# Constant-matrix products in TensorE's idle stretches: a DeltaNet, Conformer and mixture-of-experts layer on one core

## The chip, the core and the metric

The kernel runs on one core of a Trainium2 chip. The metric is the device time of one execution in microseconds. TensorE multiplies matrices, VectorE and ScalarE work elementwise, GpSimd fills constants, SyncE issues almost all transfers. The profile calls them PE, DVE, ACT, POOL and SP, and PE's weight loads PEld.

## The reference

One layer on 256 tokens, with 16 learned tokens ahead of them, width 1024, all in float32:

```
h = concat(meta, x)                                  # 272 x 1024
hn = rms_norm(h);  proj = hn @ w_in                  # q, k, v, alpha, beta, out-gate, GLU
branch A: short conv, SiLU, gated delta rule in chunks, gated norm, @ w_dn_out
branch B: GLU, 31-tap conv, LayerNorm, swish, @ w_conv_out
h += (sigmoid(gA) * yA + sigmoid(gB) * yB) @ w_out
hn = rms_norm(h);  logits = hn @ w_router + b        # 32 experts
top 4 per token, softmax over them
h += sum over the chosen experts of gate * expert(hn) # clamped SwiGLU, 1024 -> 2 x 1024 -> 1024
out = rms_norm(h)[16:]
```

## The kernel before

The program is one block per engine, written out by hand: each engine runs its list in order and waits on semaphores. Nothing reorders the work; the order of TensorE is the order of the calls in the TensorE block (lines 671 to 1046).

**Front.** GpSimd writes constants, first `ones`, a 128x128 matrix in the tile `early` (line 446), and last the identity that TensorE's transposes need (lines 450 and 451). TensorE waits for the identity and for the rows of parameters that the DMAs bring (lines 676 and 677), turns these rows in two transposes (678, 679), then waits until x is normed (the semaphore `x_normed`) and turns the 272 tokens in 24 transposes, three for each of eight column tiles (687). ScalarE and VectorE take turns in copying the eight results to `hnT`, and when all are there the first input projection begins: `project(i)` is eight matmuls of 128x272 that accumulate one tile of 128 columns (line 699, issued through the helper `mm` at line 674). Float32 matmuls stand in the trace as two instructions each, so `project` has 16, and most groups of the trace have line 674.

**Middle.** Projections, the delta rule and the convolution branch follow; the weights of `project` come in groups of 2 MB, each group loaded when the group two before it has been used (lines 372 to 376).

**Router chain.** `out_tile` (line 907) makes the four tiles of `y @ w_out`. For each of two token tiles VectorE and ScalarE norm the rows, `turn_router(t)` turns them in eight transposes (917), and `logits(t)` makes the 32 router logits with eight matmuls of 128x32 (924). VectorE then finds the top four and builds the masks; TensorE counts tokens per expert with a triangular matrix and `ones` (941 to 947), VectorE makes one-hot matrices of places, and `gather(0)` collects expert 0's tokens with 16 matmuls (950).

**Experts.** Each expert has slots for 64 tokens: `gate_up` (32 matmuls of 512 columns), `turn_gu`, the next expert's `gather`, and `down` (16 matmuls). Two sets of gate/up weights (8 MB each) and one of down weights (4 MB) are kept. SyncE's queue reloads a quarter of a set when TensorE has finished with that quarter:

```
sp.wait_ge(s_lg, NT)
load_gate_up(1, 1, 3)
for e in range(2, E):
    next_gate_up(e, e)      # each quarter: after gate_up of expert e-2 has used it
    next_down(e - 1, e - 1) # each quarter: after down of expert e-2 has used it
```

The first line waits for both logits; the queue works in order, so a quarter that isn't free holds up all behind it. One further block of tokens, for an expert with more than 64, runs after the 32 experts. Last come the final norm and the stores.

Of the kernel before, what the change touches and what calls it, by code (L numbers as in the profile page):

```python
# [21 lines left out]
P = 128  # L22
# [43 lines left out]
def build(nc, x, meta_tokens, norm_mix_g, w_in, conv_qkv_w, a_log, dt_bias, dn_norm_g, w_dn_out,  # L66
# [3 lines left out]
    with ExitStack() as ctx:  # L70
# [3 lines left out]
        def sem(name):  # L74
            return ctx.enter_context(nc.semaphore(name))
# [97 lines left out]
        ones, tri, tris = early[:, 0:P], early[:, P:2 * P], early[:, 2 * P:3 * P]  # L173
# [23 lines left out]
        pb = [psum[:, i, :] for i in range(8)]  # L197
# [12 lines left out]
        s_pool, s_const = sem("pool_step"), sem("consts_made")  # L210
# [71 lines left out]
        def turned(t, k):  # L282

            return pb[6 * t + k // 4][:, (k % 4) * P:(k % 4 + 1) * P]
# [28 lines left out]
        def mix_group(g):  # L313

            s = mix_w[g % 2] if g != 12 else ring[:, KT * GU + 2 * KT * TOK:KT * GU + 2 * KT * TOK + KT * 512]
            if g < 6:
                c0 = [0, HW_, 2 * HW_, 3 * HW_ + 2 * H + HW_ + 512, 3 * HW_ + 2 * H + HW_, 3 * HW_ + 2 * H][g]
                src = w_in[0][:, c0:c0 + 512].rearrange("(k p) n -> p k n", p=P)
            elif g < 10:
                src = w_merge[0][:, (g - 6) * 512:(g - 5) * 512].rearrange("(k p) n -> p k n", p=P)  # L320
            elif g < 12:
                src = (w_conv_out if g == 10 else w_dn_out)[0].rearrange("(k p) n -> p k n", p=P)
                return src, s.rearrange("p (k n) -> p k n", k=4)
            else:
                src = w_out[0][:, (g - 12) * 512:(g - 11) * 512].rearrange("(k p) n -> p k n", p=P)
            if g == 13:
                s = mix_w[0]
            return src, s.rearrange("p (k n) -> p k n", k=KT)
# [343 lines left out]
        def _(pe):  # L672
            def mm(o, l, r, a=True, z=True, **kw):
                return nc.tensor.matmul(o, l, r, start=a, stop=z, **kw)  # L674

            pe.wait_ge(s_const, 4)
            pe.wait_ge(s_rows, 16 * 11)
            nc.tensor.transpose(pb[0][:, 0:N_COLS], rowsA[0:N_COLS, :], ident[0:N_COLS, 0:N_COLS]).then_inc(s_ptr, 1)
            nc.tensor.transpose(pb[1][:, 0:WIDE * CT], rowsB[0:WIDE * CT, :], ident[0:WIDE * CT, 0:WIDE * CT]).then_inc(s_ptr, 1)

            pe.wait_ge(s_cols, 2)
            for k in range(KT):
                if k == 0:
# [95 lines left out]
            for u in (1, 2):  # L779
                n, c0 = UNITS[u]  # L780
# [16 lines left out]
            for l in range(N_LVL):  # L797
                pe.wait_ge(s_lyv, solved)
                for u in lvl_units[l]:
                    n, _ = UNITS[u]  # L800
# [4 lines left out]
                for u in lvl_units[l]:  # L805
                    n, _ = UNITS[u]
# [78 lines left out]
            _, wc = mix_group(10)  # L885
# [13 lines left out]
            _, wd = mix_group(11)  # L899
# [17 lines left out]
            def turn_router(t):  # L917

                pe.wait_ge(s_r4, t + 1)
                for k in range(KT):  # L920
                    last = nc.tensor.transpose(turned(t, k), hN[:, t, k * P:(k + 1) * P], ident[:, :])
                last.then_inc(s_r5, 1)

            def logits(t):
                pe.wait_ge(s_wr, 16)
                pe.wait_ge(s_r6, 4 * (t + 1))
                pe.wait_ge(s_hv, KT // 2 + t + 1)
                for k in range(KT):
                    last = mm(pb[2 + 2 * t][:, 0:E], hn2T[:, k, t * P:(t + 1) * P], wr[:, k, :], k == 0, k == KT - 1)
                last.then_inc(s_lg, 1)  # L930
# [5 lines left out]
            out_tile(1, 1)  # L936
            logits(0)
            turn_router(1)
            logits(1)

            pe.wait_ge(s_msk, 4)
            mm(pb[0][:, 0:E], tris[:, :], msk[:, 0, :])
# [2 lines left out]
            for t in range(NT):  # L945
                last = mm(pb[3][0:E, 0:P], msk[:, t, :], ones[:, :], t == 0, t == NT - 1)
            last.then_inc(s_pos, 1)


            def gather(S, n):  # L950
# [626 lines left out]
```

## Time and profile before

| | us |
|---|---|
| median of 3 runs | 1342.17 |
| the three runs | 1342.48, 1336.53, 1342.17 |
| the profiled execution | 1342.0 |
| its span, first to last instruction | 1340.3 |
| outside the span | 1.7 |
| TensorE busy | 1252.5 (93%) |
| TensorE weight loads | 676.4 (50%) |
| VectorE busy | 460.3 (34%) |
| ScalarE busy | 147.5 (11%) |
| mean granted TensorE clock | 0.978 |
| moved from and to HBM | 449.03 MB, mean 335 GB/s |

Shares of busy time are means over stages with different limits: the first 340 us are the layer's mixer and router, the rest are 33 passes of the expert loop, which read nearly all the weights. The granted clock is given as a share of full speed: 1.00 is 2.4 GHz, 0.50 is 1.2 GHz; it has only these two levels here, and a value between them is a mean over a stretch in which it changed. A matmul's duration in the trace reaches to the end of its pipeline, so the pace of a stream is read from the time that a row of them takes together, not from the mean of one.

### The profile page before, as it was taken

The numbers are of one execution on the slowest core, as the hardware profiler recorded it, in microseconds if no ns is written. First come the engines' busy times: TensorE is split into PE (matmuls) and PEld (weight loads), VectorE is DVE, ScalarE is ACT, GpSimd is POOL, SyncE is SP. The second block draws the span as 40 slices with busy tenths as digits, with TensorE's granted clock in tenths as the row PEclk, the third lists the DMA queues.
The fourth block names the chain that finished last, engine by engine and source line by source line (L and its number), as shares of the span: only waits on it lengthen the run. The fifth ranks groups of instructions, "written<-read, shape, count | busy, mean of one in ns | idle before, by whom it ended". The sixth has DMA issues, their size and how long they took to land.

```text
span 1340.3 us, 14962 instructions
## 1 busy us (share of the span) xinstructions
PE 1252.5 (93%) x6484; PEld 676.4 (50%) x6484; DVE 460.3 (34%) x962; ACT 147.5 (11%) x275; POOL 7.6 (1%) x27
## 2 busy tenths in 40 slices
PE   6999999997999999999999999999999999999996
PEld 4888888874544444544444443333333344333333
DVE  2675885443332222332222223222222233222223
ACT  2233001302100000100000000000000000000001
POOL 2000000000000000000000000000000000000000
PEclk9989889998899999999999999999999999999999
DMA  5331112496799999999999999999999999999990
GB/s 176 126 126 64 63 64 83 153 396 245 294 382 404 416 416 416 417 418 418 416 418 418 416 417 416 417 417 418 418 417 417 417 417 417 416 418 417 418 366 34
DMA packets 89218, 449.03 MB, mean 335 GB/s; under 512 B 7169, under 2 KB 7402, under 8 KB 55322
## 3 DMA queue, kind: packets, MB, share of 16 engines
q1 hardware_dynamic: 89010, 447.90, 82.9%
q8 instruction: 54, 0.88, 0.3%
q10 hardware_dynamic: 136, 0.10, 0.1%
q14 instruction: 18, 0.15, 0.0%
HBM read 446.93 MB, written 1.05 MB: 334 GB/s over the span
## 4 chain that ended last, share of the span: by engine, by line
PE 52%; DMA 37%; SPq 6%; DVE 3%; ACT 1%; issue 1%; DVEq 0%; ACTq 0%
PE psum L674 50%; DMA ring<-in_w_down 36%; SPq L357 6%; PE psum L977 1%; PE psum L687 1%; DVE ring L1319 0%; DMA acc<-in_x 0%; PE psum L959 0%; ACT work L634 0%; DVE ring L1180 0%; DVE acc L1476 0%; ACT ring L484 0%; DVE acc L1549 0%; DVE ring L1176 0%; DVE ring L1312 0%
## 5 line engine op out<-in xcount | busy, mean ns | idle before, releaser
L674 PE MATMUL psum<-ring,work 128*64 128x512 f32 (+1 forms) x3192 | 704.8, 594 | 49.2 <-DMA ring<-in_w_down 24.1
L674 PEld LDWEIGHTS psum<-ring,work 128*64 128x64 f32 (+1 forms) x3192 | 243.6, 137 | 487.7 <-issue 386.8
L674 PE MATMUL psum<-work 128*128 128x64 f32 (+3 forms) x1744 | 247.4, 331 | 6.6 <-DVE work L1276 2.9
L1451 DVE COPY work<-psum 128x512 f32<-128x512 f32 x33 | 22.8, 692 | 637.6 <-PE psum L674 637.6
L674 PE MATMUL psum<-ring 128*128 128x256 f32 (+7 forms) x1016 | 235.0, 389 | 4.9 <-DVE ring L1312 2.7
L674 PEld LDWEIGHTS psum<-work 128*128 128x128 f32 (+3 forms) x1744 | 189.5, 191 | 42.7 <-issue 29.6
L674 PEld LDWEIGHTS psum<-ring 128*128 128x128 f32 (+1 forms) x1016 | 184.7, 198 | 49.1 <-issue 18.6
L1476 DVE TENSOR_TENSOR acc<-acc,psum 128x1024 f32<-128x1024 f32 x66 | 80.4, 1218 | 21.1 <-PE psum L674 21.1
L630 ACT ACTIVATE work<-psum 128x512 f32<-128x512 f32 x33 | 19.7, 597 | 435.4 <-PE psum L674 435.4
L642 ACT ACTIVATE work<-psum 128x512 f32<-128x512 f32 x33 | 19.7, 597 | 287.8 <-PE psum L674 287.8
L1248 DVE SCALAR_TENSOR_TENSOR ring<-ring,dwc 128x256 f32<-128x256 f32 x120 | 50.1, 479 | 0.8
L1458 DVE TENSOR_TENSOR work<-psum,tab 128x512 f32<-128x512 f32 x64 | 41.0, 683 | 1.2 <-PE psum L977 1.2
L977 PEld LDWEIGHTS psum<-ident,work 128*128 128x128 f32 x264 | 28.3, 141 | 26.0 <-ACT work L630 26.0
L1447 DVE TENSOR_TENSOR work<-psum,cols 128x512 f32<-128x512 f32 x34 | 23.5, 692 | 49.5 <-PE psum L674 49.5
L977 PE MATMUL psum<-ident,work 128*128 128x128 f32 x264 | 36.0, 279 | 0.9 <-DVE work L1451 0.9
L638 ACT ACTIVATE work<-work 128x512 f32<-128x512 f32 x33 | 20.8, 631 | 110.0 <-DVE work L1461 110.0
L1470 DVE TENSOR_TENSOR work<-work 128x512 f32<-128x512 f32 x33 | 22.8, 692 | 1.1
L634 ACT ACTIVATE work<-psum 128x256 f32<-128x256 f32 x34 | 13.1, 384 | 91.5 <-PE psum L959 91.5
L1466 DVE SCALAR_TENSOR_TENSOR work<-work 128x512 f32<-128x512 f32 x33 | 22.5, 681 | 0.0
L1442 DVE TENSOR_SCALAR work<-iota,tab 128x128 f32<-128x128 f32 x64 | 21.9, 341 | 0.0
L959 PEld LDWEIGHTS psum<-ident,work 128*128 128x128 f32 x68 | 7.1, 145 | 24.3 <-issue 24.3
L1090 DVE SCALAR_TENSOR_TENSOR ring<-psum,cols,ring 128x271 f32<-128x271 f32 (+2 forms) x36 | 17.9, 498 | 1.3
(205 smaller groups left out, 348.8 us busy)
## 6 DMA issues: line engine op xcount, KB each, us to landing
ring<-in_w_gate_up SPq DMA_DIRECT2D x132, 2048.0 KB, 23.5
ring<-in_w_down SPq DMA_DIRECT2D x132, 1024.0 KB, 24.7
ring<-in_w_in SPq DMA_DIRECT2D x6, 2048.0 KB, 8.4
ring<-in_w_merge SPq DMA_DIRECT2D x4, 2048.0 KB, 8.3
ring<-in_w_out SPq DMA_DIRECT2D x2, 2048.0 KB, 10.1
ring<-in_w_conv_out SPq DMA_DIRECT2D x1, 2048.0 KB, 8.3
ring<-in_w_dn_out SPq DMA_DIRECT2D x1, 2048.0 KB, 8.6
acc<-in_x SPq DMA_DIRECT2D x1, 1024.0 KB, 5.4
```

Of the source, the lines that this page charges most:

```text
L357: sp.dma_start(dst, src).then_inc(s_dn[q], 16)
L638: nc.scalar.activation(sg[:, :, :], tS[:, :, 0, :], ACT.Sigmoid, scale=1.702).then_inc(S["sig"][0], 1)
L674: return nc.tensor.matmul(o, l, r, start=a, stop=z, **kw)
L977: last = nc.tensor.transpose(pb[2 + f // 4][:, (f % 4) * P:(f % 4 + 1) * P], gu_s[:, f * P:(f + 1) * P], ident[:, :])
L1248: ins = V.scalar_tensor_tensor(out=ucT[:, c, :], in0=src, scalar=w, in1=ucT[:, c, :], op0=ALU.mult, op1=ALU.add)
L1442: V.tensor_scalar(og[:, t, :].rearrange("p (a s) -> p a s", a=2), row.unsqueeze(1).to_broadcast([P, 2, SLOTS]), slot, gate, ALU.is_equal, ...
L1447: V.tensor_tensor(dst, pb[4].rearrange("p (k s) -> p k s", k=KT), gain, ALU.mult).then_inc(S["xg"][0], 1)
L1451: V.tensor_copy(gu_s[:, 512:1024], pb[1]).then_inc(S["ev"][0], 1)
L1458: V.tensor_tensor(tS[:, f, :, :], pb[2 + b].rearrange("p (f g s) -> p f g s", f=FT // 2, g=2), bias[:, f, :].unsqueeze(3).to_broadcast([P, ...
L1466: V.scalar_tensor_tensor(out=hid[:, :, :], in0=tS[:, :, 1, :], scalar=1.0, in1=tS[:, :, 0, :], op0=ALU.add, op1=ALU.mult).then_inc(S["a"][ ...
L1470: V.tensor_tensor(hid[:, :, :], hid[:, :, :], sg[:, :, :], ALU.mult).then_inc(S["hid"][0], 1)
L1476: V.tensor_tensor(a, a, psum[:, 6:8, :], ALU.add).then_inc(S["add"][0], 1)
```

## The change

A helper `keep_warm(count, n, bank)` issues `count` matmuls of `ones` with `ones` (repeated to n columns) into a PSUM bank that nothing reads. It is called in five places: nine of 256 columns ahead of the parameter transposes, as soon as `ones` is written; seven behind them, ahead of the wait for the normed x; three ahead of `logits(1)`; five behind `logits(1)`, ahead of the wait for the masks; and five behind the counts, ahead of `gather(0)`. Nothing is removed.

```
+            def keep_warm(count, n, bank):
+
+                for _ in range(count):
+                    mm(pb[bank][:, 0:n], ones, ones[:, :].unsqueeze(1).to_broadcast([P, n // P, P]) if n > P else ones)
+
+            pe.wait_ge(s_const, 1)
+            keep_warm(9, 2 * P, 7)
             pe.wait_ge(s_const, 4)
             pe.wait_ge(s_rows, 16 * 11)
             nc.tensor.transpose(pb[0][:, 0:N_COLS], rowsA[0:N_COLS, :], ident[0:N_COLS, 0:N_COLS]).then_inc(s_ptr, 1)
             nc.tensor.transpose(pb[1][:, 0:WIDE * CT], rowsB[0:WIDE * CT, :], ident[0:WIDE * CT, 0:WIDE * CT]).then_inc(s_ptr, 1)
 
+            keep_warm(7, 2 * P, 7)
             pe.wait_ge(s_cols, 2)
...
             logits(0)
             turn_router(1)
+            keep_warm(3, 2 * P, 5)
             logits(1)
+            keep_warm(5, 2 * P, 5)
 
             pe.wait_ge(s_msk, 4)
             mm(pb[0][:, 0:E], tris[:, :], msk[:, 0, :])
...
                 last = mm(pb[3][0:E, 0:P], msk[:, t, :], ones[:, :], t == 0, t == NT - 1)
             last.then_inc(s_pos, 1)
+            keep_warm(5, 2 * P, 5)
```

At the start of TensorE's list stood the two parameter transposes (lines 678 and 679) and the input transposes; a matmul counts once here, where the trace has two instructions:

```order
L671 UNCONDITIONAL_BRANCH
L678 MATMUL psum<-ident,ring 128x109
L679 MATMUL psum<-ident,ring 128x124
L687 MATMUL psum<-ident,ring 128x16
L687 MATMUL psum<-ident,ring 128x128 x2
```

Now, with the transposes at lines 685, 686 and 695 of the changed file:

```order
L671 UNCONDITIONAL_BRANCH
L674 MATMUL psum<-early 128x256 x9
L685 MATMUL psum<-ident,ring 128x109
L686 MATMUL psum<-ident,ring 128x124
L674 MATMUL psum<-early 128x256 x7
L695 MATMUL psum<-ident,ring 128x16
L695 MATMUL psum<-ident,ring 128x128 x2
```

Nine products of `early` (the tile that holds `ones`) stand ahead of the parameter transposes and seven behind them; the input transposes keep their place behind both.

In TensorE's list of the router chain, from the second `turn_router` (lines 921 before and 929 now) to `gate_up` of expert 0 (64x512):

```order
-L921 MATMUL psum<-ident,work 128x128 x8
+L929 MATMUL psum<-ident,work 128x128 x8
+L674 MATMUL psum<-early 128x256 x3
 L674 MATMUL psum<-ring 128x32 x8
+L674 MATMUL psum<-early 128x256 x5
 L674 MATMUL psum<-msk,early 128x32 x3
 L674 MATMUL psum<-early,msk 32x128 x2
-L674 MATMUL psum<-work 128x64 x16
-L959 MATMUL psum<-ident,work 128x128 x2
-L1035 MATMUL psum<-ident,gat 32x128 x2
+L674 MATMUL psum<-early 128x256 x5
+L674 MATMUL psum<-work 128x64 x16
```

Three products stand ahead of the second logits, five ahead of the counts (128x32 and 32x128 from `msk`) and five ahead of the gather (128x64), which with all behind it keeps its order.

## Rows read from the trace of the kernel before

**Rows 1.** The chain that ended last, by engine, and its first long transfer wait.
```profile
PE 52%; DMA 37%; SPq 6%; DVE 3%; ACT 1%; issue 1%; DVEq 0%; ACTq 0%
...
697.19 23.87 DMA ring<-in_w_down
```

**Rows 2.** Stretches: from:to us, length, PE busy (instructions), PEclk, DMA share, GB/s.
```profile
340.50:350.00 9.50, 9.50 (x36) 0.65 0.01 6
350.00:370.50 20.50, 17.68 (x97) 0.93 1.00 407
400.00:700.00 300.00, 292.01 (x1526) 1.00 1.02 416
700.00:1285.00 585.00, 548.04 (x2823) 1.00 1.02 417
```

**Rows 3.** Timeline of the front: start, length, engine, line, operation [idle before].
```profile
0.81 0.20 POOL L446 MEMSET early<- 128x128 f32 x1 [0.29 <-POOLq L1567]
...
8.38 0.41 PE L678 MATMUL psum<-ident,ring 109*128 109x109 f32 x1 [8.38 <-DMA ring<-in_conv_dw_w]
...
12.43 6.71 PE L687 MATMUL psum<-ident,ring 16*128 16x16 f32 x24 [3.43 <-DVE ring L1075]
...
13.40 0.49 ACT L493 ACTIVATE ring<-psum,cols 128x272 f32<-128x272 f32 x1 [3.47 <-PE psum L687]
...
14.25 0.50 DVE L1079 TENSOR_SCALAR ring<-psum,cols 128x272 f32<-128x272 f32 x1 [1.97 <-PE psum L687]
```

**Rows 4.** Stretches of the front, TensorE alone, columns as in rows 2.
```profile
19.77:22.77 3.00, 3.00 (x7) 1.00 0.21 25
23.00:26.00 3.00, 3.00 (x15) 1.00 0.00 0
75.00:81.00 6.00, 6.00 (x15) 0.51 0.47 178
```

**Rows 5.** Timeline of TensorE in the router chain, columns as in rows 3.
```profile
310.63 1.04 PE L921 MATMUL psum<-ident,work 128*128 128x128 f32 x8
...
318.38 1.75 PEld L674 LDWEIGHTS psum<-ring 128*128 128x128 f32 x15 [0.24 <-issue]
...
321.58 1.09 PE L921 MATMUL psum<-ident,work 128*128 128x128 f32 x8 [1.34 <-DVE work L1351]
324.31 3.60 PE L674 MATMUL psum<-ring 128*128 128x32 f32 x16 [1.63 <-DVE ring L1355]
330.12 1.49 PE L674 MATMUL psum<-msk,early 128*128 128x32 f32 x6 [2.22 <-DVE msk L1376]
331.54 1.06 PE L674 MATMUL psum<-early,msk 128*32 128x128 f32 x4
334.27 7.09 PE L674 MATMUL psum<-work 128*128 128x64 f32 x32 [1.66 <-DVE work L1442]
...
343.55 15.71 PE L674 MATMUL psum<-ring,work 128*64 128x512 f32 x64
...
361.06 3.68 PE L674 MATMUL psum<-work 128*128 128x64 f32 x32
```

**Rows 6.** Stretches of the router chain and expert 0, columns as in rows 2.
```profile
323.30:334.20 10.90, 6.08 (x26) 0.50 1.01 413
334.30:341.30 7.00, 7.00 (x33) 0.50 0.90 370
343.60:347.00 3.40, 3.40 (x9) 0.50 0.00 0
347.20:359.00 11.80, 11.80 (x58) 1.00 0.76 297
367.70:371.00 3.30, 3.30 (x10) 0.50 0.91 367
```

**Rows 7.** 128x256 products by form, 162.8 to 166.2 us (half clock) and 275 to 285.
```profile
L674 PE MATMUL psum<-ring 128*128 128x256 f32 x8 | 3.6, 626 | 0.0
...
L674 PE MATMUL psum<-ring 128*128 128x256 f32 x48 | 10.5, 379 | 0.0
```

More of the change, by code:

```diff
@@ L674, in mm, with keep_warm @@
                 return nc.tensor.matmul(o, l, r, start=a, stop=z, **kw)
+            def keep_warm(count, n, bank):
+                for _ in range(count):
+                    mm(pb[bank][:, 0:n], ones, ones[:, :].unsqueeze(1).to_broadcast([P, n // P, P]) if n > P else ones)
+            pe.wait_ge(s_const, 1)
+            keep_warm(9, 2 * P, 7)
             pe.wait_ge(s_const, 4)
@@ L679, in _ @@
             nc.tensor.transpose(pb[1][:, 0:WIDE * CT], rowsB[0:WIDE * CT, :], ident[0:WIDE * CT, 0:WIDE * CT]).then_inc(s_ptr, 1)
+            keep_warm(7, 2 * P, 7)
             pe.wait_ge(s_cols, 2)
@@ L938, in _ @@
             turn_router(1)
+            keep_warm(3, 2 * P, 5)
             logits(1)
+            keep_warm(5, 2 * P, 5)
             pe.wait_ge(s_msk, 4)
@@ L947, in _ @@
             last.then_inc(s_pos, 1)
+            keep_warm(5, 2 * P, 5)
             def gather(S, n):
```

## The prediction, written before the changed kernel was run

> **What bounds the kernel now.** I read the chain that ended last first. Half of the span is TensorE's products and over a third is waiting for transfers of w_down [rows 1]. In order of time the two don't alternate: the first long wait of this kind, 23.87 us for a piece of w_down, stands at 697 [rows 1], ahead of it the chain is almost all TensorE, and behind it one such wait follows another. So the end is set by the stream of expert weights. Whether earlier work can move that end is read from the transfers' share by stretch: from 400 to 1285 us the 16 engines are full (416 to 417 GB/s), and so they are from 350 to 370, but in the 9.5 us from 340.5 to 350 they move next to nothing, a share of 0.01 [rows 2]. In that gap the queue waits for TensorE: the next gate/up weights may be loaded only when expert 0's gate/up products have read the old ones, and these begin at 343.55 [rows 5]. From 350 on the stream hardly pauses. So every microsecond by which expert 0's products come earlier is a microsecond at the end, until those 9.5 us are used up; and what the front of the kernel gains moves everything behind it, the loads too, since they are released by TensorE's progress. TensorE bounds the front itself: the chain goes through it from 12.43 on.
>
> Then I looked for TensorE running below its clock. At the start the clock column reads 1.00, but the products show otherwise: 7 from 19.77 to 22.77, against 15 in the 3.0 us from 23 on [rows 4], so the first 3 us ran at the lower level, 1.2 GHz. In the router chain the column itself says it: 0.50 from 323.3 to 343.5 and on to about 347, and again from 367.7 to 371 [rows 6]. Ahead of the first fall TensorE had run 16 narrow products (logits of the first token tile; their weight loads are the row at 318.38), been idle for 1.3 us and made 8 transposes [rows 5]; the clock came back after 3.5 us of unbroken gate/up products. The 7.09 us of gather in between, busy throughout, did not bring it back.
>
> **The change, front.** The first nine fillers are 18 instructions of 128x256. At half clock 8 of that shape take 3.6 us, 0.45 each; at full clock 48 take 10.5, 0.22 each [rows 7]. They can start when the ones are written, at about 1.1 [rows 3], and would end at 9.2 if the clock never rose. It came back 3.1 us after the first products began in [rows 4], and took nearly 6 us in the slowest case, 75 to 81 [rows 4]; so the fillers end between about 7 and 8.2, ahead of the parameter rows that TensorE waits for until 8.38 [rows 3]. Cost nothing; even at 9.2 the two parameter transposes would only be 0.8 us late, and nothing needs them before 12.43. The next seven (14 instructions) start at 9.0 and take 3.1 us at full clock: done at 12.1, just ahead of the first input transposes at 12.43. At half clock they take 6.3, end at 15.3, and cost 2.9.
>
> The gain: 24 transposes take 6.71 us now [rows 3]; at full clock 8 of them take 1.04 [rows 5], 24 would take 3.1, a gain of 3.6. ScalarE and VectorE empty the eight tiles in turn, 0.49 and 0.50 us each [rows 3], 2 us for either, so they keep up. I take 3.4, since the clock may sink before the last ones. After them the clock is open: these transposes alone did not raise it in this run, so it probably falls during them, and the first projection starts low again. That costs now 3.1 us at half, 1.55; a slow return of 6 us would cost 3.0, none at all 0. The returns in [rows 4, 6] took 3.1, 3.3, 3.5 and nearly 6 us, 4.0 on average, which makes the change 0.4 for the worse (bounds 1.55 better, 1.4 worse). **Front: 3.0 us gained**, bounds 5.2 gained to 2.9 lost.
>
> Here a rule bears. "TensorE: Matmul & The Clock Gate" of the Trainium skill, section "Part 4: PE-mode transpose", says that transposes do not count as activity for the clock and that the full clock doesn't engage for them, with about 275 ns each in a kernel. That they don't raise the clock, this trace bears out; that they don't use it, it does not: 0.13 us each at clock 1.00 against 0.28 at the start. By the whole rule the front would lose the 0.4 and gain nothing.
>
> **The change, router.** All of it lies on the path. Before it: second transposes until 322.67, logits 324.31 to 327.9, masks on VectorE until 330.12, counts until 332.6, one-hots until 334.27, gather until 341.36, small products until 343.55, then gate/up [rows 5]. The three waits that the fillers get are 1.6, 2.2 and 1.7 us. Six instructions take 1.3 at full clock and 2.7 at half; ten take 2.2 or 4.5. So at full clock the first two fit and the third costs 0.5; at half they cost 1.1, 2.3 and 2.8, and hold up the logits, the counts and the gather queued behind them, which VectorE and the next load (released by the logits) wait for.
>
> What a full clock is worth: logits 3.60 to 1.75 (the first tile's row), 1.85; counts 2.5 to about 1.3, 1.2; gather 7.09 to 3.68 (the row at 361.06), 3.4; the small products 2.2 to 1.4, 0.8, below which VectorE's and ScalarE's copies hold them; and 1.75 in the first 3.5 us of gate/up.
>
> Which of them come depends on where the clock falls and returns. The work ahead of the first filler is unchanged, so I expect the fall near 323 as now. Then the first filler costs 1.1 and the second 2.3; but the second is 4.5 us of unbroken wide products, longer than the usual return (3.1 to 3.5 us), so the clock should be back at its end. Sum: +1.1 +2.3 -1.2 +0.5 -3.4 -0.8 -1.75 = 3.25 gained. Expert 0's down products now run 3.3 us at half clock [rows 6], worth 1.65; with other timing that may or may not recur, and no later expert shows it. I take half, 0.8 gained, bounds 1.65 each way.
>
> **Sum:** 1342.0 (profiled execution) - 3.0 - 3.25 - 0.8 = 1334.95; the median of the runs is 0.17 above that execution: **1335.0 us**. This case's own range is 1332 to 1338.
>
> **Rivals.** (1) *The clock holds.* If the first filler comes in time, nothing falls: -1.85 -1.2 +0.5 -3.4 -0.8 -1.75 = 8.5 gained, within the 9.5 that the transfers' gap allows; with the front and 0.8, 1330. For it: the fall at 323 came only after 4.9 us of thin work, and the filler starts before it. Against: at most 0.6 us before it. (2) *The fillers run at half clock and never raise it* (the other side). The gather's 7 us show that a busy engine isn't enough, and the second and third filler are separated by 2.2 us of waiting and 2.5 of counts. Then +1.1 +2.3 +2.8 = 6.2 lost ahead of gather, nothing won; less the front's 3.0, 1345.3. It decides at the second filler: if the clock is not back by the counts, the third costs as well. (3) *It returns only in the third filler:* 6.2 - 3.4 - 0.8 - 1.75, 0.25 lost, with the front 1339.3. (4) *The front gives nothing or costs:* transposes as slow as before (by the rule above) or the second filler at half clock: 0.4 to 2.9 lost there, with the router's 4.05 gained 1338.4 to 1340.9. (5) *The weight stream hides it*, and the change doesn't shorten anything: 1342; against it speaks the empty stretch from 340.5 to 350.
>
> **How the numbers follow.** Forecast 0.35, rival 1 0.25, rival 2 0.13, rival 3 0.12, rival 4 0.10, rival 5 0.05. The range 1329 to 1345 takes in rivals 3 to 5 whole and most of 1 and 2. A measurement tells about 0.5% from no change, so faster means below 1335.5: all of rival 1 and over half of the forecast, with a little of the others, 0.48. Slower means above 1348.9: rival 2 when the front fails with it, 0.06. The same: 0.46.
>
> **What would show it.** Right: the input transposes in 3 to 4 us from about 12.4 and the first projection at 16 to 17; gather in about 3.7 us; gate/up of expert 0 ahead of 341 (front included) and at clock 1.00 from its first product; the transfers' empty stretch down from 9.5 us to under 6. Wrong: transposes still 6.7 us long, or begun at 15; clock 0.50 through the third filler and the gather; fillers of 4 us each and gate/up later than 343.

## The result and the profile after

| kernel | median us | runs | lowest to highest |
|---|---|---|---|
| before | 1337.74 | 6 | 1336.53 to 1342.48 |
| with the fillers | 1330.15 | 6 | 1328.29 to 1331.95 |

The ratio is 0.9929, 95% interval 0.9914 to 0.9944: 7.6 us less by the medians. The profiled executions are 12.3 us apart (1342.0 and 1329.7; spans 1340.3 and 1328.0), since the one of before was among its slowest runs. The chain that ended last, from the profile with the fillers, by engine: its shares have hardly moved from [rows 1], the end is still the stream of weights.

```profile
PE 52%; DMA 38%; SPq 5%; DVE 3%; ACT 1%; issue 1%; DVEq 0%; ACTq 0%
```

TensorE's timeline of the front in the changed kernel (start, length, engine, line, operation), to be read against [rows 3]:

```profile
1.06 7.15 PE L674 MATMUL psum<-early 128*128 128x256 f32 x18 [1.06 <-POOL eps L448]
8.46 0.28 PE L685 MATMUL psum<-ident,ring 109*128 109x109 f32 x1 [0.24 <-DMA ring<-in_conv_dw_w]
8.58 0.27 PE L686 MATMUL psum<-ident,ring 124*128 124x124 f32 x1
8.69 3.19 PE L674 MATMUL psum<-early 128*128 128x256 f32 x14
12.58 4.28 PE L695 MATMUL psum<-ident,ring 16*128 16x16 f32 x24 [0.71 <-DVE ring L1086]
17.50 16.54 PE L674 MATMUL psum<-ring 128*128 128x272 f32 x64 [0.64 <-ACT ring L493]
```

Both groups of fillers end in time. The 24 transposes take 4.28 us for 6.71, and the first projection begins at 17.50 for 19.77. It starts at half clock again, as the first row of the stretches below shows.

The router chain in the changed kernel, same view, to be read against [rows 5]:

```profile
319.45 1.09 PE L929 MATMUL psum<-ident,work 128*128 128x128 f32 x8 [1.34 <-DVE work L1362]
320.38 1.46 PE L674 MATMUL psum<-early 128*128 128x256 f32 x6
322.19 1.94 PE L674 MATMUL psum<-ring 128*128 128x32 f32 x16 [0.34 <-DVE ring L1366]
323.96 2.40 PE L674 MATMUL psum<-early 128*128 128x256 f32 x10
...
327.13 0.62 PE L674 MATMUL psum<-early,msk 128*32 128x128 f32 x4
327.68 2.42 PE L674 MATMUL psum<-early 128*128 128x256 f32 x10
329.94 3.68 PE L674 MATMUL psum<-work 128*128 128x64 f32 x32
...
334.78 13.96 PE L674 MATMUL psum<-ring,work 128*64 128x512 f32 x64
```

Stretches of the changed kernel (from:to, length, PE busy, PEclk, DMA share, GB/s), for [rows 2, 4, 6]:

```profile
17.50:20.80 3.30, 3.30 (x7) 0.50 0.90 105
...
319.50:323.80 4.30, 3.96 (x29) 1.00 0.98 412
323.90:330.00 6.10, 6.10 (x34) 1.00 1.03 418
330.00:334.00 4.00, 4.00 (x37) 1.00 1.04 419
...
338.00:340.00 2.00, 2.00 (x13) 1.00 0.50 131
...
356.40:360.00 3.60, 3.60 (x18) 1.00 1.02 420
```

The clock stays at 1.00 from the second transposes through the gather to expert 0's down products. Only the third filler makes anything wait. From the start of the second transposes to the end of expert 0's gate/up it takes 348.74 - 319.45 = 29.29 us; before it was 359.26 - 321.58 = 37.68 [rows 5], 8.39 more. I call this the router stage below. The transfers' empty 9.5 us have shrunk to 2 us at half rate, at 338.

Where the 12.3 us between the profiles come from: 2.13 ahead of the second transposes (321.58 to 319.45; between 72 and 218 us both profiles have 23.8 us at 0.50, so this is the front's), 8.39 in the router stage, and 1.7 behind it (981.0 us from the end of the stage to the end of the span before, 979.3 now), where the half clock of expert 0's down products [rows 6] has not come back.

### The profile page after: what moved, and what is told of

The parts are those of the page before. It is cut to its first block, busy times and chain, and to the rows that moved or that the text cites. A ratio compares the mean times of both kernels' runs of the same rounds, so it can differ in the third digit from the quotient of the medians.

```text
span 1328.0 us, 15078 instructions
## 1 busy us (share of the span) xinstructions
PE 1255.3 (95%) x6542; PEld 680.5 (51%) x6542; DVE 460.3 (35%) x962; ACT 147.3 (11%) x275; POOL 7.6 (1%) x27
## 4 chain that ended last, share of the span: by engine, by line
PE 52%; DMA 38%; SPq 5%; DVE 3%; ACT 1%; issue 1%; DVEq 0%; ACTq 0%
PE psum L674 50%; DMA ring<-in_w_down 38%; SPq L357 5%; PE psum L988 1%; DVE ring L1330 0%; DMA acc<-in_x 0%; ACT work L634 0%; PE psum L970 0%; PE psum L695 0%; DVE ring L1191 0%; DVE acc L1487 0%; ACT ring L484 0%; DVE acc L1560 0%; DVE ring L1187 0%; DVE ring L1323 0%
## 5 line engine op out<-in xcount | busy, mean ns | idle before, releaser
L674 PE MATMUL psum<-work 128*128 128x64 f32 (+3 forms) x1744 | 243.8, 329 | 5.0 <-DVE work L1287 2.9
L674 PEld LDWEIGHTS psum<-work 128*128 128x128 f32 (+3 forms) x1744 | 186.3, 188 | 40.6 <-issue 29.6
```

## The experiments

My theory after the result: the three wide products (of 256 columns) ahead of the second logits hold the clock, the fives behind them keep it for the counts and the gather (rival 1 of the prediction), and each microsecond so won passes to the end. The rivals: the front gives most of it; any two of the router's fillers would do; a busy engine is what counts; the first profile was a lucky one. All ratios are against runs of before on the same chip.

| kernel | median | ratio to before (95%) | router stage |
|---|---|---|---|
| before again | 1339.69 | 0.9995 (0.9981 to 1.0010) | 37.63 |
| front only | 1338.13 | 0.9987 (0.9971 to 1.0003) | 37.68 |
| router only | 1334.59 | 0.9948 (0.9926 to 0.9971) | 29.27 |
| without the first router filler | 1331.85 | 0.9948 (0.9927 to 0.9968) | 31.90 |
| first router filler alone | 1335.27 | 0.9960 (0.9947 to 0.9973) | 36.85 |
| narrow router fillers | 1340.01 | 1.0005 (0.9990 to 1.0021) | 43.27 |
| third filler of 25 | 1335.95 | 0.9976 (0.9962 to 0.9991) | 37.90 |
| the change again | 1331.68 | 0.9930 (0.9912 to 0.9947) | 29.26 |
| without the nine | 1330.18 | 0.9926 (0.9913 to 0.9939) | 29.26 |
| first tile among the transposes | 1327.63 | 0.9916 (0.9898 to 0.9933) | 29.27 |
| decay columns spread | 1327.88 | 0.9922 (0.9898 to 0.9945) | 29.28 |
| both rearrangements | 1322.47 | 0.9868 (0.9854 to 0.9883) | 29.26 |
| change, filler in expert 0 | 1324.31 | 0.9891 (0.9871 to 0.9910) | 29.26 |
| both, filler in expert 0 | 1322.89 | 0.9884 (0.9864 to 0.9905) | 29.26 |

**The kernel before, again.** No edit.

> The kernel before, unchanged, for a second profile. Its six runs lie at 1336.5 to 1338.0 (four) and at 1342.2 to 1342.5 (two), and the profile that the prediction was read from is of the slower kind (1342.0). Theory A: the two kinds differ in the granted clock, so a run near 1337 shows fewer microseconds at clock 0.50, about 5 us of time less, in the router chain (323 to 347) or in expert 0 (367.7 to 371). Theory B: they differ in the transfers: the same clock record, and a longer stretch of expert weights. If it is again near 1342, nothing is told apart.

The second profile is of a run of 1341.33 us, near the first's 1342.0, and its router stage is the same to 0.05 us, so this does not tell the two theories apart; the runs of before on that chip spread from 1336.28 to 1343.08.

**Front only.**

```
-            keep_warm(3, 2 * P, 5)
             logits(1)
-            keep_warm(5, 2 * P, 5)
...
-            keep_warm(5, 2 * P, 5)
```

> The nine and seven fillers at the front stay, the router's thirteen are out. Theory A (each part gives what the two profiles show: 2.2 us at the front, about 10 in the router chain and expert 0): input transposes 4.3 us long, first projection at 17.5, gather 7.1 us at clock 0.50 as before, and 2.2 us less than before, near 1335.5 with before at 1337.7. Rival: the front's gain is lost on the way, in a wait for weights: no change, within 0.5 us. Rival: most of the whole gain comes from the front: 1331 to 1332.

The median lies 2.8 below before's, but the interval takes in no change. Router stage and gather are those of before. The front gave less than expected in this profile: the clock is at 0.50 from 14.8 on, while the transposes run, so they take 5.42 us and not 4.3, and the first projection begins at 18.53. The first rival isn't excluded by the time; the second is.

**Router only.**

```
-            pe.wait_ge(s_const, 1)
-            keep_warm(9, 2 * P, 7)
...
-            keep_warm(7, 2 * P, 7)
```

> The router's fillers (three, five, five) stay, the front's are out. Theory A: the front as before (transposes 6.7 us, first projection at 19.8), the clock at 1.00 from the second transposes through the gather and gate/up of expert 0, gather 3.7 us, and 5.4 us less than before's median (the whole gain of 7.6 less the front's 2.2), near 1332.3. Rival (the fillers run at half clock in a good part of the runs, as the prediction had it): 1334 to 1336, with a spread over 4 us.

6.3 us by the medians. The stage has its full gain, the front is that of before (first projection at 19.81). The spread (1327.95 to 1336.44) is wide, as the rival had it, but in the profile not for its reason: the fillers ran at full clock, and the half clock lies behind the stage, in experts 0 and 1 (about 355 to 362 and 369 to 375).

**Without the first router filler.**

```
-            keep_warm(3, 2 * P, 5)
             logits(1)
```

> As the change, without the three fillers ahead of the second logits. Theory A (it is the first filler that keeps the clock from falling): the clock falls at about 321, logits at half clock (3.6 us), the second filler runs at half clock for 4.3 us, delays the counts by 2.1, and brings the clock back, gather at 3.7 us: 3 to 5 us over the change, 1333 to 1335. Rival (the first filler is idle work, the second and third alone keep the clock): within 1 us of the change's 1330.2.

Timeline and stretches of this kernel:

```profile
319.74 3.59 PE L674 MATMUL psum<-ring 128*128 128x32 f32 x16 [1.64 <-DVE ring L1365]
323.15 3.65 PE L674 MATMUL psum<-early 128*128 128x256 f32 x10
...
330.14 3.68 PE L674 MATMUL psum<-work 128*128 128x64 f32 x32
```

```profile
319.00:325.60 6.60, 5.86 (x22) 0.50 1.00 414
325.80:345.00 19.20, 19.20 (x115) 1.00 0.82 317
```

The clock falls at 319, logits take 3.59 us, and the second filler starts at half clock and brings it back before its end. This is the course that the prediction took for likeliest. The stage costs 2.6 us more than the change's. So the first filler is what prevents the fall; the second repairs it if it happens. The time alone would not say so: the median is 1.7 above the change's, for the 3 to 5 expected, and the intervals of the two overlap.

**First router filler alone.**

```
             logits(1)
-            keep_warm(5, 2 * P, 5)
...
-            keep_warm(5, 2 * P, 5)
```

> As the change, with only the three fillers ahead of the second logits in the router chain; the two fives are out. Theory A (each stretch of thin work needs its own): logits at full clock, then the clock falls during the masks or the counts (322 to 327) and the gather runs at half, 7.1 us, with the small products and the first 3.5 us of gate/up: 5 to 6 us later than the change's gate/up end, less the 0.5 that the third filler costs: near 1335. Rival (holding it once is enough): within 1 us of the change.

Its timeline:

```profile
321.15 1.46 PE L674 MATMUL psum<-early 128*128 128x256 f32 x6
322.95 1.94 PE L674 MATMUL psum<-ring 128*128 128x32 f32 x16 [0.34 <-DVE ring L1364]
327.11 1.49 PE L674 MATMUL psum<-msk,early 128*128 128x32 f32 x6 [2.22 <-DVE msk L1385]
...
331.25 7.09 PE L674 MATMUL psum<-work 128*128 128x64 f32 x32 [1.66 <-DVE work L1451]
```

As theory A had it: logits at full clock, then counts and gather at half. Of the 8.4 us only 0.8 are left in the stage, which ends 7.6 us later than the change's where 5 to 6 were expected. Of the 4.0 us by which this profile's span is below that of before, 1.35 lie ahead of the stage and 1.8 behind it, where the clock does not fall in expert 0. So one filler does not hold the clock through the whole chain. Whether the first two would hold it without the third was not tried.

**Narrow fillers.** The same time on TensorE with 32 columns; three, five and five become six, ten and ten.

```
+            def keep_busy(count, bank):
+                for _ in range(count):
+                    mm(pb[bank][:, 0:32], ones, ones[:, 0:32])
```

> As the change, with the router's 3, 5 and 5 fillers of 256 columns replaced by 6, 10 and 10 of 32 columns, which keep TensorE as long (0.109 us an instruction at full clock, 0.22 at half, by the router logits). Theory A (it is wide products, not a busy engine, that hold the clock): the clock falls at about 321, the fillers run at half clock and hold up logits, counts and gather by 1, 2 and 3 us, gather 7.1 us, gate/up of expert 0 about 6 us later than it would be without them: the router then loses 5 to 6 against before, the front gains 2: 3 to 4 us slower than before. Rival (a busy engine holds it): as the change, 7 to 10 us faster than before.

Stretches of this kernel, and its gather:

```profile
315.30:316.10 0.80, 0.80 (x10) 0.98 1.06 451
316.20:340.70 24.50, 24.50 (x114) 0.50 0.71 292
```

```profile
320.55 4.46 PE L674 MATMUL psum<-early 128*128 128x32 f32 x20
...
331.50 7.07 PE L674 MATMUL psum<-work 128*128 128x64 f32 x32
```

By the profile's count TensorE is busy without a break for 24.5 us, and the clock stays at 0.50 all through. The stage is 5.6 us longer than before, 14 longer than the change's. That is the price of the prediction's rival 2 (6.2), got by other means. By time it is the same as before, 3 to 4 us were expected; this profile has all that lies ahead of the stage 5.0 us earlier than the change's first (314.42 for 319.45), which the fillers can't explain; the last section comes back to it.

**A third filler of 25.**

```
             last.then_inc(s_pos, 1)
-            keep_warm(5, 2 * P, 5)
+            keep_warm(25, 2 * P, 5)
```

> As the change, with 25 fillers instead of five ahead of the first gather: 40 more instructions of 0.213 us, 8.5 us more ahead of expert 0. Theory A (each microsecond ahead of expert 0 is one at the end, since the weight stream waits for it): gate/up of expert 0 starts 8.5 us later than in the change, the transfers' empty stretch grows by about that, and the end is 8 to 8.5 us later than the change's: 1338 to 1339 where the change has 1330.2, 1 to 2 below before. Rival (the stream has slack that takes it up): gate/up later by 8.5, the end by 0 to 4 us only.

Stretches of this kernel:

```profile
320.00:340.00 20.00, 20.00 (x120) 1.00 0.83 337
340.00:345.00 5.00, 5.00 (x29) 1.00 0.00 0
345.00:350.00 5.00, 5.00 (x26) 1.00 0.79 287
```

The stage is 8.6 us longer than the change's, the transfers stop for over 5 us again, and what follows takes 981.3 us to the end of the span, not less than before's 981.0. So in this profile the delay goes to the end. By the medians it is 5.8, and by the ratios (0.9976 for 0.9929) some 6, which is less than the 8 expected; their intervals leave some 3 to 9, so it is the profile and not the time that puts the rival (0 to 4) out.

**The change again, and without the nine.**

```
-            pe.wait_ge(s_const, 1)
-            keep_warm(9, 2 * P, 7)
```

> The change itself once more, for a second profile and beside the three that follow. Theory A (the first router filler holds the clock): 1.00 from the second transposes to the end of expert 0's gate/up, as in the first profile, and 7 to 10 us less than before, near 1330. Rival (the first profile was a lucky one): a stretch of 0.50 between 318 and 345, and a gain under 6.

> As the change, without the nine fillers ahead of the parameter transposes; the seven behind them stay. Theory A: the seven start at about 9 at half clock, take 4.5 to 6 us instead of 3.2, and the input transposes begin 1 to 2.5 us later than 12.5, at full clock (4.3 us): the first projection at 18.5 to 19.5 against 17.5, and 1 to 2 us more than the change at the end. Rival (the prediction's bound): the transposes begin at 15 and run at half clock, first projection at 22, 4 us more than the change.

The change repeats: 0.9930, and the stage is 29.26. Its profiled run took 1334.5, though, 4.8 us more than the first one: more than all of that lies behind the stage, where the span has 986.4 us left instead of 979.3. Stretches of this second profile of the change:

```profile
73.20:76.50 3.30, 3.30 (x9) 0.50 1.00 383
...
353.10:359.80 6.70, 5.85 (x14) 0.50 0.81 310
359.90:366.60 6.70, 6.70 (x26) 1.00 1.01 382
366.80:373.40 6.60, 6.60 (x15) 0.50 0.73 284
```

Without the nine the seven fillers start at half clock and still bring it up (4.93 us for 3.19), the transposes begin at 13.56 and take 4.31, the first projection begins at 18.51. The change's second profile has it at 18.14, and the times of the two can't be told apart. The 1 to 2 us expected at the end do not show; what the nine are worth, these runs don't tell.

**First tile among the transposes; decay columns spread; both.** The first puts each of the first projection tile's eight products behind the transposes of two tiles later (the helper `first_tile` and the last two calls are left out here):

```
+                if k >= 2:
+                    first_tile(k - 2)
```

The second takes the 24 products of 8 columns out of their place ahead of the GLU gate's projection (the helper `decay_cols` and the lines taken out are left out here):

```
             for i in range(V0, GB0):
                 project(i)
+                if i < GB0 - 1:
+                    decay_cols(i - V0)
```

> As the change, with the eight products of the first projection tile put among the input transposes, each behind the transposes of two tiles later. Nothing is added. Theory A (the 24 transposes let the clock fall, and the wait for the last copies is 0.64 us): with a wide product in each group the clock stays at 1.00 through the front, and the second tile starts about 2 us earlier than in the change: 2 us less at the end. Rival (the copies on ScalarE and VectorE hold each group): TensorE waits among the transposes and nothing is gained, within 0.5 us.

> As the change, with the 24 products of 8 columns (the decay and beta columns), which now stand in a row ahead of the projection of the GLU gate and after which the clock is at 0.50 for 3.4 to 6.8 us in every profile, spread in three groups of eight behind three of the projections ahead. Nothing is added. Theory A: no clock of 0.50 between 70 and 80, 1.7 to 3.4 us less at the end than the change. Rival (the projections there are held by ScalarE's and VectorE's reading, or the same gap opens later in VectorE's chain at 110): the fall goes, the end doesn't move by more than 0.5.

> The change with both rearrangements: the first projection tile among the input transposes, and the decay columns in three groups behind projections. Theory A (they remove two different stretches of half clock, at 17 and at 72): the gains add up, 4 to 5 us less than the change, near 1325.5, ratio to before near 0.990. Rival (what one gives the other takes, since the later falls, near 155, 182 and 209, then last longer): no better than either alone, 1327.7.

Stretches of the kernel with the decay columns spread, and of the one with both:

```profile
68.00:80.00 12.00, 12.00 (x54) 1.00 0.46 156
```

```profile
12.00:30.00 18.00, 17.68 (x84) 1.00 0.53 133
60.00:80.00 20.00, 20.00 (x97) 1.00 0.30 106
300.00:345.00 45.00, 42.44 (x243) 1.00 0.92 363
```

Each removes its stretch of half clock and adds nothing; all three profiles with the first tile among the transposes show no fall ahead of 68 us. The medians are 2.3 to 4 us below the change's two (1330.15 and 1331.68), but the ratios, 0.9916 and 0.9922, have intervals that overlap the change's, so neither alone is told from it. Together they give 0.9868, 17.6 us less than before, and clear of the change's interval: by the ratios some 8 us less than the change, where 4 to 5 were expected. The profile shows where a surplus can come from: in the stretches of half clock between 150 and 220 us, which neither rearrangement touches, the clock is at 0.50 for 10.2 us here and for 17.0 in the change's first profile. The version with both and the filler below has 13.6 there, so this can't be counted on. This version beats both kernels.

**A filler in expert 0's wait for its down products**, in the change and in the version with both:

```
                 turn_pt(MAIN, n + 1)
+                if n == 0:
+                    keep_warm(4, 2 * P, 7)
```

> The change with four more fillers of 256 columns in expert 0, in the wait ahead of its down products (1.9 us, in which 8 instructions take 1.7 at full clock). The stretch from the end of expert 0's gate/up to the last instruction was 979.9 us where the clock held there and 987 where it fell twice (353 to 360, 367 to 374). Theory A (these falls are what spreads the change's runs over 8 us): no clock of 0.50 between 345 and 375, that stretch 980, the runs within 4 us, the median 1 to 2 us below the change's, near 1329.5. Rival (the end is not set there, the fall only goes along with late transfers): the same spread and median as the change, 1331.

> The best version so far with the same four fillers in expert 0. Theory A: its profile has a fall from 347.0 to 350.4 ahead of the down products, which costs 1 us (980.9 against 979.9); without it 0.5 to 1 us less, 1321.5 to 1322. Rival: with the stream of weights already at its full rate ahead of expert 0, nothing: 1322.5, within 0.3.

Stretch of the change with this filler:

```profile
345.00:375.00 30.00, 29.80 (x149) 1.00 1.01 402
```

No fall, 978.9 us from the end of the stage to the end of the span, and 0.9891. The interval (0.9871 to 0.9910) lies just below that of the change, 0.9912 to 0.9947; the runs spread over 4.5 us, where the change's two sets spread over 3.7 and 7.8, so a narrower spread is not shown. The median fell by more than the 1 to 2 us expected, and this profile reaches the router stage 5.2 us earlier than the change's first (314.30 for 319.45), so not all of the difference is the filler's; the last section shows where these 5.2 us come from. In the version with both the same filler gives nothing that can be told.

## Why the prediction was right or wrong

The measured time, 1330.15, lies in the range (1329 to 1345), below the likeliest case's own range (1332 to 1338). What happened was rival 1, "the clock holds", which I gave 0.25.

**The step that failed** is "the work ahead of the first filler is unchanged, so I expect the fall near 323 as now". It didn't fall. I had read the fall as settled by the thin work ahead of it, and counted 0.6 us of filler as too little; so the forecast's router sum put a half-clock filler, half-clock logits and a late return into the chain and came to 3.25 us gained, where the stage gained 8.39. Why so short a filler is enough, no run shows. All ten profiles of kernels with the three groups of router fillers, from more than one chip, keep 1.00 through the router stage; without the first one the clock falls (at 318.8, ahead of the logits), and without the other two it falls at 325.2. With the sum of rival 1 the stage gains 8.5; it gained 8.39. Its pieces came out near their prices: gather 3.68 as taken from the row at 361 [rows 5], logits 1.94 for 1.75, and 0.5 for the third filler, behind which the gather begins 2.2 us after the counts (327.75 to 329.94) and not 1.7. Fillers that run at half clock with no return were priced at 6.2; in the narrow kernel they cost 5.6.

**The front** was mis-sized: 2.3 us at the first projection, not 3.0, and between 1.2 (front only, 18.53) and 2.5 in other profiles with the same front. The term is the transposes' 3.4, and it was wrong twice. At full clock they took 4.28 us, not 3.3: I priced them by the eight router transposes of 128 rows (1.04), but a group here has one transpose of 16 rows and two of 128 and takes 0.53 at full clock, where three of the router's would take 0.39; why, the runs don't show. And the clock need not last: in six profiles it fell while the transposes ran, at about 15, and they took 4.96 to 5.43 us. The other term, the slow start of the first projection, was put at 0.4 worse; in the first profile it is 0.2 us longer at half clock (3.3 for 3.1), 0.1 worse. Its slowest case, read as nearly 6 us in [rows 4], was 6.8 (clock at 0.50 from 74.0 to 80.8). In two profiles the first projection starts at full clock, 12 products in 2.99 us. The transposes and the first projection in the change's second profile, and in the change with a filler in expert 0:

```profile
12.36 5.14 PE L695 MATMUL psum<-ident,ring 16*128 16x16 f32 x24 [0.66 <-DVE ring L1086]
18.14 7.16 PE L674 MATMUL psum<-ring 128*128 128x272 f32 x22 [0.64 <-issue]
```

```profile
12.35 4.28 PE L695 MATMUL psum<-ident,ring 16*128 16x16 f32 x24 [0.55 <-DVE ring L1088]
17.27 2.99 PE L674 MATMUL psum<-ring 128*128 128x272 f32 x12 [0.64 <-ACT ring L493]
```

The rule of the Trainium skill's page "TensorE: Matmul & The Clock Gate", section "Part 4: PE-mode transpose", that transposes don't count as activity for the clock, fits eight of the ten profiles in which fillers stand ahead of an unbroken row of them: the clock fell during the row or soon after it, but in two it did not. In its other half, that the full clock doesn't engage for transposes, the trace differs: their pace rose with the clock, 24 in 4.28 us against 6.71.

**The down products of expert 0**, 0.8 gained with bounds of 1.65 each way: the first profile gained the 1.7, the second lost 5.4 (986.4 against 981.0). The bounds were too narrow, since two falls of 6.7 us can follow each other there, the second one in expert 1's first products.

**That the end follows expert 0**, and that the transfers' gap is the limit, held: rival 5 is out by the change's own gain and by the profile with a third filler of 25. **The base** was high: I measured the sum from 1342.0, where the runs of before lie between 1336 and 1343. Rival 1 from there, with the sizes measured, gives the change's first profile; but its second profile is only 7.6 us below that of before (spans 1332.7 and 1340.3), and so are the medians. What two single profiles differ by is not the gain of the median run. So two agreements are luck: the forecast's gain (7.2 us) is near the 7.6 between the medians, though its router term was less than half of what the stage gained and its base too high; and rival 1's 1330 is the measured median, though from a base 4.4 us above before's median of 1337.74.

## What to carry to other kernels

Where a chain of small steps leaves TensorE thinly used, a few wide products of a constant can pay: here they stood in waits that would be there anyway, and the work behind them ran at full clock. Ahead of the fall the router's first two groups held nothing up; behind a fall the wide products brought the clock back too, but ran at half clock first (2.6 us without the first filler), and the first group alone did not hold it as far as the gather. Better than fillers is work of the kernel's own: wide products put among transposes, and narrow products spread among wide ones, gave some 8 us together by the ratios, part of which may be chance, with nothing added. Read the granted clock over all stages first, and don't price a step by a single profile when runs of the same kernel differ by 6 us.

## What was not expected of the hardware

A busy TensorE was not enough for the full clock: in the narrow kernel 24.5 us without a break of products and transposes of 32 to 128 columns stayed at 0.50, and the gather of before did so for 7 us.

The same code shows half-clock stretches of different lengths from run to run. In the middle of the layer, which the change doesn't touch, the stretch from 73 us lasts 3.3 us in the change's second profile and 6.8 in its first (here a row of the first), and falls in expert 0 come in some profiles and not in others.

```profile
72.00:78.80 6.80, 6.80 (x19) 0.50 0.55 208
```

The profiles together show what these stretches go along with. In eight of them the code ahead of the router stage is the change's. Where the clock is at 0.50 for 17 us there (narrow fillers; change, filler in expert 0) the stage starts at 314.42 and 314.30; with 24 to 27 us, in four profiles, it starts at 317.02 to 319.45; with 31, in two, at 320.23 and 320.31. This is where the 5.0 and 5.2 us noted above come from. Behind the stage, over all sixteen profiles, 978.9 to 980.0 us are left where the clock doesn't fall again before 400 us, 980.3 to 981.3 where it falls once, for some 3.4 us, and 985.7 and 986.4 where it falls twice, for some 7 us each. So most of what profiles of the same code differ by is half clock. For the middle this is a comparison of profiles, not an experiment, and what makes the clock fall in one run and not in another stays open.
